# x blocks in the converting DMA queue, and two of the returning x blocks fetched later

## What was changed

In the opening x's blocks are issued from POOL, in quarter blocks of two chunks, in one row with the weight loads: x 0, slices 0, 2, 1, 3, FFN parts 0 and 1, x 1, part 2, slice 4, x 2, slice 5, x 3, and the next two loads of the plan. No load in this row waits for another; only their order of issue is bound. Norms wait for quarters instead of halves. Later, x's first and second block are fetched back from other steps n of the branch projections, and the third and fourth during the output projection, each after the first product of the block two before it and after all branch steps.

```diff
--- before.py
+++ after.py
@@ -549,6 +549,16 @@
         u1_off = [W_OFF + 8192, W_OFF + SLOT * 2 + 8192]
         u1_w = [view(o_, BF16, 2048) for o_ in u1_off]
 
+        xsem = [B.new_sem("xload") for _ in range(4 * NT)]
+        x_tok = []
+
+        def x_in(T):
+            x_tok.append([])
+            for k in range(4):
+                early_q.append(B.dma("pool", xT[:, 2 * k:2 * k + 2, T * TB:(T + 1) * TB], xT_v[:, 2 * k:2 * k + 2, T * TB:(T + 1) * TB],
+                                     xsem[4 * T + k], (), early_q[-1:]))
+                x_tok[T].append(early_q[-1])
+
         def w_ensure(i):
             while W["next"] <= i and W["next"] < len(plan):
                 j = W["next"]
@@ -566,12 +576,16 @@
                 if j == 0:
                     W["load"][j] = []
                     for q in range(3):
+                        if q == 2:
+                            x_in(1)
                         early_q.append(B.dma("pool", slots[k][:, q * 2048:(q + 1) * 2048], wb_d[:, offs[j] + q * 2048:offs[j] + (q + 1) * 2048],
                                              s_w0[q], lead.get(("part", q), []), early_q[-1:]))
                         W["load"][j].append(early_q[-1])
                 else:
                     W["load"][j] = B.dma("pool", slots[k][:, 0:n], wb_d[:, offs[j]:offs[j] + n],
-                                         wsem[k], deps)
+                                         wsem[k], deps, early_q[-1:] if j < 3 else ())
+                    if j < 3:
+                        early_q.append(W["load"][j])
                 W["next"] += 1
 
         def w_get(key):
@@ -606,27 +620,15 @@
         t_cv = B.dma("sp", cvs[:], cv_d, s_c)
         t_cC = B.dma("sp", cC[0:32, :], cC_d, s_c)
         t_cl = [t_cA, t_cv, t_cC]
-        xsem = [B.new_sem("xload") for _ in range(2 * NT)]
-        x_tok = []
-
-        def x_in(T, deps=()):
-            x_tok.append([B.dma("sp", xT[:, 4 * k:4 * k + 4, T * TB:(T + 1) * TB], xT_v[:, 4 * k:4 * k + 4, T * TB:(T + 1) * TB],
-                                xsem[2 * T + k], deps) for k in range(2)])
-
         x_in(0)
-        ada_early(0, [x_tok[0][0]])
-        for i in (2, 1, 3):
+        for i in (0, 2, 1, 3):
             ada_early(i)
-        x_in(1, [ada_load[3]])
-        lead[("part", 2)] = [x_tok[1][0]]
         w_ensure(0)
         ada_early(4)
-        x_in(2, [ada_load[4]])
-        ada_early(5, [x_tok[2][0]])
-        x_in(3, [ada_load[5]])
-        lead[1] = [x_tok[3][0]]
-        w_ensure(1)
-        lead[2] = [W["load"][1]]
+        x_in(2)
+        ada_early(5)
+        x_in(3)
+        w_ensure(2)
 
         t_const = B.op("dve", lambda e: e.memset(ones_b[:], 1.0))
         t_ebz = B.op("dve", lambda e: e.memset(ebrow[0:8, :], 0.0))
@@ -887,7 +889,7 @@
             return r
 
         def norm0(T):
-            x8 = [x_tok[T][c // 4] for c in range(8)]
+            x8 = [x_tok[T][c // 2] for c in range(8)]
             info = nb0(T, x8, [], [], phase="stats")
             if T == 0:
                 for k in range(2):
@@ -1515,10 +1517,10 @@
                 w_release(("ab", i), ab_w[i] + u_rd[1])
             if n + 8 < len(ab):
                 z_load(n + 8)
-            if n in (20, 22, 24, 26):
-                load_x((n - 20) // 2, 0, gv_done + [ts])
-            if n in (25, 27, 29, 31):
-                load_x((n - 25) // 2, 1, ts_all[n - 1:n + 1] + ([] if n < 31 else [ts]))
+            if n in (21, 27):
+                load_x((n - 21) // 6, 0, gv_done + [ts])
+            if n in (25, 29):
+                load_x((n - 25) // 4, 1, ts_all)
 
 
         po[0] = U_OFF
@@ -1548,6 +1550,9 @@
                 to = mm_group(psum[:, ob, :], [(wo[:, kc, dd * 128:(dd + 1) * 128], hT[:, kc, tsl]) for kc in range(8)], [lt] + [m_tok[(d_, T)] for d_ in range(8)], ob)
                 wo_rd[d // 4].append(to)
                 wo_T[T].append(to)
+                if d == 0 and T < 2:
+                    for k in range(2):
+                        load_x(T + 2, k, gv_done + ts_all + [to])
                 tx = B.op("dve", lambda e, d=d, ob=ob, tsl=tsl: e.scalar_tensor_tensor(
                     xT[:, d, tsl], psum[:, ob, :], g1[:, d:d + 1], xT[:, d, tsl], ALU.mult, ALU.add),
                     deps=[to, x_back[T][d // 4]] + mod_tok[1])
```

## The program it belongs to

```python
mod = (silu(c) @ w_ada + b_ada).reshape(b, 9, d)
sh0, sc0, g0, sh1, sc1, g1, sh2, sc2, g2 = [mod[:, j] for j in range(9)]

h = rmsnorm(x) * (1 + sc0) + sh0                    # FFN 1, d_ff = 2816
x = x + 0.5 * g0 * ((silu(h @ w_gate) * (h @ w_up)) @ w_down)

h = rmsnorm(x) * (1 + sc1) + sh1                    # token mixers
proj = h @ w_in                                     # q, k, v, u, gv, gates
y_a = diff_attention(q, k, v, ...) @ w_a_proj
y_b = spatial_gating(gelu(u), gelu(gv), ...) @ w_b_proj
merged = sigmoid(gate_a) * y_a + sigmoid(gate_b) * y_b
x = x + g1 * (merged @ w_o)                         # output projection

h = rmsnorm(x) * (1 + sc2) + sh2                    # FFN 2, as FFN 1
x = x + 0.5 * g2 * ((silu(h @ w_gate2) * (h @ w_up2)) @ w_down2)
```

## Where the time went without the edit

| | |
|---|---|
| time, median of 3 runs (lowest to highest) | 1985.55 us (1913.14 to 2191.91) |
| the profiled execution's own time | 1913.99 us |
| its span on the slowest core (all cores) | 1912.4 us (1893.8 to 1912.4) |
| granted TensorE clock, by core | 0.988 to 0.99 |
| busy: PE, DVE, ACT, POOL | 93%, 60%, 38%, 18% of the span |
| converting queue (q0) | 9360 packets, 74.45 MB, 22.0% of 16 engines |
| other queue (q1) | 38928 packets, 69.05 MB, 12.3% |
| chain that ended last | PE 84%, DMA 6%, issue 4%, DVE 3%, ACT 2% |
| of it DMA | arena<-wblob 3%, arena<-xspill 2%, arena<-xT 1% |
| x's first load, 8 issues of 1024 KB | median 8.7 us from issue to landing |
| x's return, 8 issues of 1024 KB | median 27.1 us from issue to landing |

### Its profile

One profiled execution on the slowest core, in us unless ns is written; L12 is line 12 of the kernel. 1 busy time (PEld: TensorE's weight loads), 2 busy tenths in 40 slices (PEclk: granted clock), 3 DMA queues, 4 the chain that ended last, 5 costly groups with the idle time before them and its releaser, 6 DMA issues.

```text
span 1912.4 us, 35637 instructions; the slowest of 8 cores (1893.8 to 1912.4 us)
## 1 busy us (share of the span) xinstructions
PE 1775.7 (93%) x12413; PEld 967.8 (51%) x12580; DVE 1142.4 (60%) x2073; ACT 722.7 (38%) x1188; POOL 348.3 (18%) x432
## 2 busy tenths in 40 slices
PE   1789999999988989998999999999999999999998
PEld 1244444444436766766776654444444444444443
DVE  2566666666686556455556522796557666666666
ACT  2531111111255666666666678842244111111110
POOL 0000000000004554455445320570000000000000
PEclk9899999999999999999999999999999999999999
DMA  9845445412361121202303224158923112211104
GB/s 164 205 72 104 80 81 97 73 33 47 75 174 54 33 59 40 51 29 57 68 24 68 73 57 112 23 111 172 205 98 67 34 34 46 54 34 34 34 1 177
DMA packets 48462, 145.80 MB, mean 76 GB/s; under 512 B 5752, under 2 KB 6944, under 8 KB 41632
## 3 DMA queue, kind: packets, MB, share of 16 engines
q0 software_dynamic: 9360, 74.45, 22.0%
q1 hardware_dynamic: 38928, 69.05, 12.3%
HBM read 184.37 MB, written 33.56 MB: 114 GB/s over the span
## 4 chain that ended last, share of the span: by engine, by line
PE 84%; DMA 6%; issue 4%; DVE 3%; ACT 2%; POOL 1%; DVEq 0%; SPq 0%; ACTq 0%; POOLq 0%
PE psum L600 74%; PE psum L1183 6%; PE psum L1125 3%; DMA arena<-wblob 3%; DMA arena<-xspill 2%; DMA arena<-xT 1%; DVE arena L767 1%; ACT arena L1145 1%; PE psum L1039 1%; ACT arena L774 1%; DMA zgate<-arena 1%; DVE arena L1202 0%; DVE arena L1158 0%; DVE arena L841 0%; PE psum L1230 0%
## 5 line engine op out<-in xcount | busy, mean ns | idle before, releaser
L600 PE MATMUL psum<-arena 128*128 128x512 bf16 (+4 forms) x8701 | 1543.0, 334 | 97.4 <-DMA arena<-wblob 25.1
L600 PEld LDWEIGHTS psum<-arena 128*128 128x128 bf16 (+1 forms) x8868 | 775.3, 98 | 835.5 <-issue 135.5
L841 DVE SCALAR_TENSOR_TENSOR arena<-psum,arena 128x512 f32<-128x512 f32 x704 | 478.8, 742 | 1.2 <-PE psum L600 0.8
L817 ACT ACTIVATE arena<-psum 128x512 f32<-128x512 f32 x176 | 104.9, 597 | 759.9 <-DVE arena L841 408.9
L820 DVE TENSOR_TENSOR arena<-arena,psum 128x512 bf16<-128x512 f32 x176 | 120.9, 687 | 316.6 <-PE psum L600 314.1
L1145 ACT ACTIVATE arena<-psum 128x1024 bf16<-128x1024 f32 (+1 forms) x288 | 268.7, 973 | 76.8 <-PE psum L1125 67.0
L193 POOL DMA_DIRECT2D arena<-wblob x65 | 35.5, 548 | 1090.5 <-PE psum L600 957.3
L1183 PE MATMUL psum<-arena 128*128 128x129 bf16 x2176 | 159.2, 221 | 18.2 <-DVE arena L1202 15.0
L1183 PEld LDWEIGHTS psum<-arena 128*128 128x128 bf16 x2176 | 130.5, 98 | 47.4 <-issue 42.9
L1158 DVE TENSOR_TENSOR arena<-arena 128x256 bf16<-128x256 bf16 (+1 forms) x184 | 81.3, 463 | 54.5 <-ACT arena L1145 46.5
L1125 PE MATMUL psum<-arena 64*128 64x256 bf16 (+1 forms) x1152 | 88.7, 267 | 5.3 <-ACT arena L1145 2.3
(11 more groups left out here) (82 smaller groups left out, 778.1 us busy)
## 6 DMA issues: line engine op xcount, KB each, us to landing
arena<-wblob POOLq DMA_DIRECT2D x21, 1536.0 KB, 12.2
arena<-wblob POOLq DMA_DIRECT2D x31, 1024.0 KB, 11.6
zgate<-arena SPq DMA_DIRECT2D x64, 256.0 KB, 2.5
arena<-zgate SPq DMA_DIRECT2D x64, 256.0 KB, 11.6
arena<-xT SPq DMA_DIRECT2D x8, 1024.0 KB, 8.7
xspill<-arena SPq DMA_DIRECT2D x32, 256.0 KB, 3.1
arena<-xspill SPq DMA_DIRECT2D x8, 1024.0 KB, 27.1
outT<-arena SPq DMA_DIRECT2D x32, 256.0 KB, 2.6
```

The costliest lines, as they stand in the source:

```text
L600: e.matmul(out_ap, l, r, start=s0, stop=s1),
L817: ta = B.op("act", lambda e, sap=sap, gb=gb: e.activation(sap[:], psum[:, gb, :], AF.Silu), deps=sdeps + [tg])
L841: tx = B.op("dve", lambda e, d=d, db=db, tsl=tsl: e.scalar_tensor_tensor(xT[:, d, tsl], psum[:, db, :], hg[:, d:d + 1], xT[:, d, tsl], ALU ...
```

## Timing with the edit

The kernel now needs 0.63% less time.

The changed kernel took 1903.87 us in the median of 6 runs, the kernel before 1915.77 us beside it: ratio 0.9937, 95% interval 0.9920 to 0.9954, so 0.6% faster. In most series some executions took longer because the cores of one die ran at a lower clock: these two medians count them (1903.4 and 1914.4 us without them), while the ratios and all times given under the experiments leave them out.

A forecast was written before the change was run, and what follows sets the result against it. TensorE fills 93% of the span, so the prediction held that only its idle time could be won: 1914 - 8 (opening) - 4 (output projection) = 1902 us, range 1890 to 1922 us.

The forecast's parts named there:

- 8 us in the opening: Opening: slice 5 and the last x block come about 8 us earlier, and all 8 us reach the steady stretch.
- 4 us in the output projection: Output projection: x's first block is back in time, ending DVE's 8.91 us wait and TensorE's loss; 4 us won.
- the chances: Whole kernel: faster by over 2% 0.03, within 2% 0.94, slower by over 2% 0.03.
- The 3.61 us taken from the trace: Output projection before the change: TensorE's loss out of the 8.91 us that DVE sits until x comes back.
- That half as many bytes compete and the first block is therefore back in time: Return of x for the output projection: with half as many bytes competing, the first block lands in time.
- That the third and fourth block, issued two blocks ahead, are in time: Output projection: these x blocks have some 27 us, near the median landing of 27.1 us, which should shrink.
- The first conditioning slice: Opening: streamed behind x without a wait, it lands at about 17.5 us instead of 22.24, 4.8 us won.
- Three hand-overs between loads, 5.7 us: Opening, up to slice 5: three waits between one load and the next disappear, 5.7 us won.
- 2 to 4 us to be lost: Opening: x's second block and two weight parts, formerly sharing the time, need 2 to 4 us more in one file.
- The 1.9 us for a hand-over: Opening: slice 5 alone takes 8.63 us, slices back to back 6.7 us each, so a hand-over costs about 1.9 us.
- the 4 MB in 9.11 us: Opening before the change: x's second block and two weight parts, loaded at the same time, took 9.11 us.
- The strongest way to the other side: Opening: x's 2 KB rows at half speed cost some 20 us more; with the third block late, 1924 us.

## Afterwards

### Why the prediction was right, and what in it was wrong

The forecast was 1902 us, from 1914 us by 8 us in the opening and 4 us in the output projection. Measured were 1903.87 against 1915.77 us. The sum was right, but its two terms were wrong in opposite directions, so that it came within 2 us was luck. The range of 1890 to 1922 us and the chances did not hang on it.

**Main cause.** The gain comes from a stall of the output projection on one core of each neighbouring pair. Before, four cores took 58.5 to 61.4 us for a stretch in which the other four took 51.8 us; changed, all take 51.8 us. With the later return of x alone, opening as before, the kernel took 1906.0 us against 1913.2 us, ratio 0.9965, and all cores took 51.8 us; with the new opening alone there was no gain (1919.1 us, ratio 1.0019), and five cores took 53.7 to 64.0 us. Of the 13.2 us between the spans of the two slowest cores (1912.4 and 1899.2 us) this stretch makes 9.6. On the slowest core before, the second half of x's first block, to which the projection is added, stood fourth of eight 1 MB loads of x in its queue, issued at 1361.8 us and landed 31.9 us later; VectorE could not add, the four PSUM banks stayed full and TensorE stopped.

**The 4 us won in the output projection.** Mechanism right, size wrong: 9.6 us on the latest core. The 3.61 us taken from the trace were only one of two pauses. A pause of 2.41 us before it, for a gate product whose gate was loaded late in the same jam, belongs to it, and after both pauses the granted clock was 0.66 over 5 us and 0.53 over 3 us, 3.1 us more. A pause of TensorE costs its length and the slow stretch behind it.

**That half as many bytes compete and the first block is therefore back in time.** It holds, but it is not the only way. Fewer bytes in flight is one way: with the third and fourth block deferred and the rest issued as before, the kernel took 1906.7 us against 1913.2. But with nothing deferred into the output projection, and the first block's halves simply ahead of the others, it took 1906.7 us too, and the half landed 10.6 us after issue. Exchanging only the third block's first half with the needed one brought 1908.3 against 1912.1 us. VectorE's waits for x were then 2.8 us on the one late core that had any, but this won 3.8 us where the larger edits won 6.5 to 7.2; so the order in the queue is a part of the cause and not all of it. Competing bytes are likely the rest, those of the neighbouring core too: from 1360 to 1375 us a late core moved 206 GB/s before, beside a neighbour with 326, and 315 GB/s with the deferral, beside one with 119. No run separates the shares.

**That the third and fourth block, issued two blocks ahead, are in time.** Right: no core of the changed kernel waits for x there, and the eight halves land after 16.2 us in the median, 21.3 us at most on the slowest core.

**The 8 us in the opening.** This is the term that failed. Slice 5 and the last block of x were to come 8 us earlier, and all 8 us were to reach the steady stretch. On the mean of the cores slice 5 landed 1.9 us earlier (78.5 to 76.6 us) and the last part of x 3.0 us (87.0 to 83.9), and the first weight load after 118 us, well inside FFN 1, is issued 1.9 us earlier on the mean of the cores (128.6 to 126.7 us) and 1.8 us at the latest one (131.1 to 129.3). The steps behind it:

- The first conditioning slice was put at about 17.5 us in place of 22.24. Changed, TensorE starts on it at 20.4 to 22.5 us over the cores; before it did at 19.2 to 22.7; the mean went from 20.8 to 21.1. The prediction read core 4, one of the late ones, and took its wait for idle bandwidth. The DMA engines were busy for 0.91 of the first 50 us there before, and 0.97 on core 0, which is early. The same bytes had to pass. "HBM Reference" of the Trainium skill, Specifications (TRN2), says that the two cores of a pair share the bandwidth of one HBM domain, about 716 GB/s. The traces agree in that each neighbouring pair has one late core and that a core moves more while its neighbour moves less, 315 beside 119 and 206 beside 326 GB/s; no run here was made with one core of a pair alone.
- Three hand-overs between loads, 5.7 us, were to go, and 2 to 4 us to be lost, since x's second block no longer shares the time with weights. From slice 3 to slice 4, 7.3 MB of float32 with that block in them, the one queue took 22.9 us on the mean of the cores and the two queues with waits 21.7, so with one hand-over less it took 1.2 us more, which is within what had been counted. On the two slowest cores it was 24.1 us (40.7 to 64.8) against 21.9 us (42.5 to 64.4): 305 against 335 GB/s. From the use of slice 4 to the landing of slice 5 the other two did count: 13.6 us on the mean against 16.1, since the DMA engines had been busy for only 0.72 of that stretch before (core 4). In all the hand-overs won 1.3 us, where 1.7 to 3.7 us had been counted; what is missing to 8 us is above all the 4.8 us of the first slice.
- The 1.9 us for a hand-over and the 4 MB in 9.11 us were read from loads of half a block. When slice 5 was issued at 71.9 us, the second half of x's third block was still on its way until 74.0 us; and what landed after 9.11 us was the first half of x's second block, the other half at 54.0 us. 4 MB therefore took 11.7 us and not 9.11.
- After slice 5, norms and gated additions on ScalarE and VectorE lead on the profiled core; they don't shorten when a load comes earlier.

**Does the opening then bring nothing?** With the return alone the latest core reached the output projection at 1377.2 us, with both at 1370.0. At the first weight load after 118 us the latest core was 0.9 us earlier in that comparison (130.2 to 129.3); the rest lies between there and the projection, 1247.0 against 1240.7 us, where TensorE waits longer for a gelu on ScalarE with the return alone (6.6 against 3.5 us). But that core is an outlier: the next latest one reached the projection at 1373.5 us. The ratios, 0.9937 for both and 0.9965 for the return, leave about 0.3% for the opening once the stall is gone. Where it lies was not isolated.

**The chances.** A chance of 0.94 within 2% was right, and the reason given holds: before, TensorE waited 25.1 us for weights in the opening and 6.0 us in the output projection, together less than the 38 us that 2% are.

**The strongest way to the other side** (x's 2 KB rows at half the speed in the converting queue, 1924 us) did not come: after 52 us neither ScalarE nor VectorE waits for an x block in the opening on the profiled core 2, while before, on core 4, ScalarE still did at 86.9 us. The stretch with x's second block in it ran at 305 instead of 335 GB/s, not at half.

### What to carry to other kernels

When a program on all cores is timed by its slowest core, read the stage on every core before costing it: a stall on the late core of each pair may be the whole difference, and saved time on an early core is none. In a queue whose loads land in the order of their issue, as all eight halves did on core 4 before, put the half that is needed first ahead of loads whose place merely falls free earlier; the median landing hides it (27.1 us here, 31.9 us for the one that mattered). Removing waits between loads wins only if the DMA engines were idle in those waits: nothing was won where they had been busy for 0.91 of the time, 2.5 us where it was 0.72.

### What had not been expected

- Within each pair of neighbouring cores one is late after the opening, by 1.1 to 5.6 us, in all six profiled executions whose cores all had a granted clock of about 0.98 or more; which of the two it is changes between executions (core 4 before, core 5 with the changed kernel).
- The stall needed no wait for x: with the new opening alone core 3 spent 64.0 us in the output projection, the longest of all, and its TensorE waits (9.9 us) were all for products with late gates.
- Where many loads stand in a queue, the issuing engine is held up too: on core 4 before, a single issue on SyncE took up to 13.1 us (at 1374.8 us), with four earlier halves still to land; with the order of the return changed alone, an issue on core 3 took 0.36 us at 1371.4 us, where all earlier halves had landed.
